# In-place low parts, sixteen landing places and a written placing of every split, in an eight-core decoder trunk

## The chip, the cores and the metric

One Trainium2 chip, all 8 cores, one program on each. Core c computes output rows 128c to 128c+127 and nothing is exchanged between cores: what depends on other rows is computed again on every core. The metric is the device time in microseconds of the slowest core, as a median of runs.

## The reference

Two decoder layers on x (1024 rows, width 1024), float32. Cut to what matters:

```
for i in 0, 1:
    mk, mv = split(mem @ w_mem_kv[i])                 # 256 memory rows, 4 heads of 64
    if i == 0: q, k, v, qm = split(x @ a_w_in)        # 12 heads of 64
               mix = dilated_attention(q, k, v)
    else:      u, v, qm = split(x @ b_w_in)
               mix = gelu(u) * (tril(W_s) . layer_norm(gelu(v)) + b_s)     # "sgu"
    y = concat(mix, memory_attention(qm, mk, mv)) @ w_out[i]
    x = layer_norm(ALPHA * x + y)
    f = (silu(x @ w_gate[i]) * (x @ w_up[i])) @ w_down[i]                  # 2816 wide
    x = layer_norm(ALPHA * x + f)
```

## The kernel before

Every product is made of three fp32r matmuls (helper `three`, L459 to L461): high x high, high x low, low x high, where high is the operand rounded by a ScalarE copy (L436) and low is what is left, by a VectorE subtraction (L441). The weights come in 202 **units** of 128x1024 float32 (512 KB), in the order in which TensorE reads them: x and the memory rows too are units. For each unit SyncE issues a transfer (L416), ScalarE makes the high part, VectorE the low part, and TensorE reads both. A unit is named by its step: `mv 1 1` is the second unit of the values of layer 1's memory, `b n i` the input projection of layer 1 (14 units), `wo L k` the output projection, `g`, `u` and `d` gate, up and down of the feed-forward part ("FFN", 66 units in a layer).

One list, STEPS, gives the order of the work, and each engine's program walks it. Attention of layer 0 is made of steps S (scores), T (turn), A (weighting) and F (fold) for each head, with projections between them. Then come the out projection, `norm 0`, `xturn 0` (the normed rows turned, L932, split again), FFN of layer 0 (steps g, u, hturn, d, the last two d units in `tail 1`), `norm 1`, `xturn 1`, the b steps, `S m1`, `T m1`, `sgu`, `A m1`, `F m1`, `wo 1 *`, `sturn`, `tail 2`, `norm 2`, `xturn 2`, and FFN of layer 1, `tail 3` and `norm 3`. All engines run in order; they wait for each other by semaphores.

Where a unit lies: it lands in a 4 KB wide `raw` slot (4 always, 4 more before the keys, 6 more when the x tiles are dead, 4 more when the value tiles are) and is split into a pair of slots, high and low (4 pairs always, 2 more early, 2 more late). A raw slot is free again when the low part is made, a pair when TensorE has read it. So late in the program 14 units can have landed unsplit and 6 more can lie split: 20 ahead of TensorE. In what step a unit is split is worked out by a greedy rule (`PACE`, L241, and the loop below it), and the high and the low part of one unit stand at the same place in ScalarE's and VectorE's programs: ahead of the step's own instructions in long steps, behind them in those of `SHORT`.

The norms (`norm_dve`, L893) work in halves of 512 columns, as does the turning of the rows (`xturn_pe`, L927), which stands behind all of the fill work (`mk 1 *` behind norm 0, `mv 1 *` behind norm 1). The spatial weights wsT (768 KB) are fetched behind unit `mv 1 1` and masked on GpSimd (L1148).

```
    if s[0] not in SHORT:
        for u in SPLITS[i]:
            split_act(act, u)
    ...
    if s[0] in SHORT:
        for u in SPLITS[i]:
            split_act(act, u)
```

Of the kernel before, what the change touches and what calls it, by code (L numbers as in the profile page):

```python
# [16 lines left out]
P = 128  # L17
# [48 lines left out]
TAIL = 2  # L66

# [68 lines left out]

def units_of(step):
# [29 lines left out]
RAW0, RAW_K, RAW_X, RAW_V = 4, 4, 6, 4  # L167

PAIR0, PAIR_B, PAIR_X = 4, 2, 2
FIRST_NARROW = UNIT_OF["k", 0]  # L170
FIRST_WIDE = UNIT_OF["wo", 0, 4]
IN_RING = [u for u, name in enumerate(UNITS) if name[0] not in ("mem", "x")]


def ring(units, always, early, late):

    slot, before, holder, span = {}, {}, {}, None
    for u in units:
        if span != (u >= FIRST_NARROW) + (u >= FIRST_WIDE):
            span = (u >= FIRST_NARROW) + (u >= FIRST_WIDE)  # L180
            there = list(range(always)) + (list(range(always, always + early)) if u < FIRST_NARROW else [])
            there += list(range(always + early, always + early + late)) if u >= FIRST_WIDE else []
            there.sort(key=lambda i: holder.get(i, -1))
            n = 0
        slot[u] = there[n % len(there)]
        n += 1
        before[u] = holder.get(slot[u])
        holder[slot[u]] = u
    return slot, before


PAIR_SLOT, PAIR_BEFORE = ring(IN_RING, PAIR0, PAIR_B, PAIR_X)
FROM_X = (RAW0 + RAW_K, PAIR0 + PAIR_B)


RELEASED, RELEASES = {}, {}
for _i, _s in enumerate(STEPS):
    for _n, _u in enumerate(units_of(_s)):
        RELEASED[_u] = _i
# [4 lines left out]
def first_use(u):  # L204
    name = UNITS[u]
    if name[0] == "mem":
        return STEP_AT["mk", name[1], 0]
    if name[0] == "x":
        return STEP_AT["v", 0, name[1]]
    if name[0] in ("mv", "v"):  # L210
        return STEP_AT[name[0], name[1], 0]
    if name[0] == "k":
        return STEP_AT["k", name[1], 0]
    if name[0] == "q":
        return STEP_AT["q", name[1]]
    if name[0] == "b":
        return STEP_AT["b", name[1], name[2] // 2 if name[1] == 2 else 0]
    if name[0] in ("g", "u"):
        return STEP_AT[name[:3]]
    return STEP_AT[name] if name in STEP_AT else STEP_AT["tail", 2 if name[0] == "wo" else 2 * name[1] + 1]  # L220


AHEAD = 13
SPLITS = [[] for _ in STEPS]


def free_at(u):

    if UNITS[u][0] == "x":
        return 0  # L230
    if UNITS[u][0] == "mem":
        return STEP_AT["T", NH - 1] + 1 if UNITS[u][1] else 0
    before = PAIR_BEFORE[u]
    if before is None:
        return STEP_AT[LAST_KEYS] + 1 if PAIR_SLOT[u] >= FROM_X[1] else 0
    step = STEPS[RELEASED[before]]
    return RELEASED[before] + (before not in RELEASES or before == units_of(step)[-1] or step[0] == "tail")

PACE = {"q": 4, "g": 4, "u": 4, "b": 3, "v": 2, "mk": 2, "mv": 2, "norm": 1, "xturn": 3, "k": 0, "hturn": 0, "tail": 0,  # L241
        ("A", 10): 2, ("T", 11): 2, ("A", 11): 2, ("F", 5): 0, ("norm", 0): 5, ("xturn", 1): 4, ("b", 0): 6, ("b", 1): 0,
        ("S", "m1"): 2, ("b", 3): 0, ("T", "m1"): 0, ("norm", 2): 0, ("xturn", 2): 5}


def pace(step):
    if step[0] in ("mk", "mv") and step[1]:
        return 0
    return PACE.get(step, PACE.get(step[:2], PACE.get(step[0], 1)))


_latest, _next = {}, len(STEPS)
for _u in reversed(range(len(UNITS))):
    _latest[_u] = _next = min(_next, first_use(_u))
_at = 0
for _u in range(len(UNITS)):
    _at = max(_at, first_use(_u) - (AHEAD if _at else 2), free_at(_u))
    while 0 < _at < _latest[_u] and len(SPLITS[_at]) >= pace(STEPS[_at]):
        _at += 1
    assert _at <= _latest[_u], UNITS[_u]  # L260
    SPLITS[_at].append(_u)

_split_at = {u: i for i, units in enumerate(SPLITS) for u in units}
_free = [0] * (RAW0 + RAW_K) + [STEP_AT[LAST_KEYS] + 1] * RAW_X + [STEP_AT["A", NH - 1] + 1] * RAW_V
_holder = [None] * len(_free)
RAW_SLOT, RAW_BEFORE = {}, {}
for _u in range(len(UNITS)):
    _there = [i for i in range(len(_free)) if not RAW0 <= i < RAW0 + RAW_K or _u < FIRST_NARROW]  # L270
    _i = min(_there, key=lambda i: (_free[i], -1 if _holder[i] is None else _holder[i], i))
    RAW_SLOT[_u], RAW_BEFORE[_u] = _i, _holder[_i]
    _free[_i], _holder[_i] = _split_at[_u], _u
LAST_EARLY = max(u for u in RAW_SLOT if RAW0 <= RAW_SLOT[u] < RAW0 + RAW_K)
# [16 lines left out]
def build(nc, a, out):  # L291
# [20 lines left out]
    R_RAW = region(RAW0 * 4 * KB)  # L312
    R_PAIR = region(PAIR0 * 8 * KB)
# [14 lines left out]

    raw_off = [R_RAW + 4 * KB * i for i in range(RAW0)] + [R_K + 4 * KB * i for i in range(RAW_K)]
    raw_off += [extra + 4 * KB * i for i in range(RAW_X)] + [R_V + (16 + 4 * i) * KB for i in range(RAW_V)]  # L330
    extra += 4 * KB * RAW_X
    pair_off = [R_PAIR + 8 * KB * i for i in range(PAIR0)] + [R_B, R_P] + [extra + 8 * KB * i for i in range(PAIR_X)]
    assert extra + 8 * KB * PAIR_X <= R_RAW
    raws = [at(f"raw{i}", [P, UNIT], F32, off) for i, off in enumerate(raw_off)]
    highs = [at(f"high{i}", [P, UNIT], F32R, off) for i, off in enumerate(pair_off)]
    lows = [at(f"low{i}", [P, UNIT], F32R, off + 4 * KB) for i, off in enumerate(pair_off)]


# [65 lines left out]
    def landed(u):  # L404
        return sem(f"raw_landed{RAW_SLOT[u]}"), 16 * sum(RAW_SLOT[v] == RAW_SLOT[u] for v in range(u + 1))

    def load_unit(sp, u):
        if RAW_BEFORE[u] is not None:
            sp.wait_ge(sem("unit_low"), RAW_BEFORE[u] + 1)
        elif RAW_SLOT[u] >= FROM_X[0] + RAW_X:  # L410
            sp.wait_ge(sem("weighted"), HEAD_AT[NH - 1] + 1)
        elif RAW_SLOT[u] >= FROM_X[0]:
            sp.wait_ge(*group_done(LAST_KEYS))
        name = UNITS[u]
        src = a["xT"][name[1]] if name[0] == "x" else a["memT"][name[2]] if name[0] == "mem" else a["w"][W_AT[name]]
# [37 lines left out]
    def part(u, lo, n):  # L453
        s = PAIR_SLOT[u]
        return highs[s][:, lo:lo + n], lows[s][:, lo:lo + n]
# [27 lines left out]
    def group_pe(pe, g):  # L483
# [3 lines left out]
        for k in range(KT):  # L487
# [30 lines left out]
        mm.then_inc(sem("group_done"), 1)  # L518
# [16 lines left out]
    def group_act(act, g):  # L535
# [9 lines left out]
        if g == ("k", 0, 0):  # L545
            act.wait_ge(sem("unit_low"), LAST_EARLY + 1)
# [308 lines left out]
    halves = (slice(0, 512), slice(512, 1024))  # L855

# [9 lines left out]
    NORM_FILL = ([("mk", 1, t) for t in range(2)], [("mv", 1, c) for c in range(2)], ())  # L866

    def xturn_act(act, i):
        for h in range(2):
            act.wait_ge(sem("x_turned"), 2 * i + h + 1)  # L870
# [440 lines left out]
```

## Time and profile before

| what | value |
| --- | --- |
| median of 3 runs | 513.95 us (513.46 to 516.34) |
| profiled execution | 515.25 us |
| its span (slowest core, core 1) | 513.4 us |
| spans of the 8 cores | 507.9 to 513.4 us |
| TensorE busy, VectorE busy, ScalarE busy | 475.2, 384.1, 310.3 us |
| transfers | 114.76 MB, mean 224 GB/s |

The span counts from the first to the last instruction of the core; the execution's own time is 1.85 us longer. Line numbers are those of the kernel before; a "raw<-w" transfer is a unit's.

### The profile page before, as it was taken

How to read it: one execution, taken by the hardware profiler on the slowest of the kernel's cores; microseconds unless marked ns; L12 is line 12 of the kernel's file. 1: busy time of each engine (PE TensorE's matmuls, PEld its weight loads, DVE VectorE, ACT ScalarE, POOL GpSimd, SP SyncE). 2: the span in 40 equal slices, each digit the busy share in tenths (PEclk: the TensorE clock that was granted, in tenths of full speed). 3: DMA queues.
4: the chain of work that ended last, by engine and by line, in shares of the span. 5: the costliest groups of instructions: out<-in, count | busy, mean ns of one | idle time of the engine just before them, and what ended most of it. 6: DMA issues, size and time to landing. Idle time of an engine off the chain costs nothing.

```text
span 513.4 us, 7062 instructions; the slowest of 8 cores (507.9 to 513.4 us)
## 1 busy us (share of the span) xinstructions
PE 475.2 (93%) x2702; PEld 412.0 (80%) x2702; DVE 384.1 (75%) x491; ACT 310.3 (60%) x407; POOL 22.3 (4%) x15
## 2 busy tenths in 40 slices
PE   5989999999999999877999999996986999999994
PEld 2989888989889998666788888894865778888883
DVE  4755745563455536678998998999786999899985
ACT  3745553443344334666877877657765598878861
POOL 0000000000000000100000300023200000030000
PEclk9899999999999999988999999999997999999998
DMA  8998331232113203899999999999986659999961
GB/s 212 328 330 279 97 120 42 82 107 100 42 45 121 84 0 124 246 323 263 306 312 334 336 311 334 330 335 304 337 298 198 211 159 307 342 330 318 330 221 41
DMA packets 32021, 114.76 MB, mean 224 GB/s; under 512 B 3690, under 2 KB 4074, under 8 KB 31988
## 3 DMA queue, kind: packets, MB, share of 16 engines
q1 hardware_dynamic: 29672, 107.77, 65.1%
q10 hardware_dynamic: 2316, 6.55, 4.0%
q8 instruction: 21, 0.34, 0.3%
q14 instruction: 12, 0.10, 0.1%
HBM read 113.78 MB, written 0.52 MB: 223 GB/s over the span
## 4 chain that ended last, share of the span: by engine, by line
PE 78%; DVE 10%; DMA 4%; ACT 4%; issue 3%; SPq 0%; DVEq 0%; ACTq 0%
PE ps L459 23%; PE ps L460 23%; PE ps L461 23%; DMA raw<-w 4%; DVE low L441 4%; PE ps L754 2%; PE ps L711 2%; ACT high L436 1%; PE ps L994 1%; PE ps L793 1%; PE ps L466 1%; PE ps L652 1%; PE ps L651 1%; DVE K L559 1%; DVE PT L727 1%
## 5 line engine op out<-in xcount | busy, mean ns | idle before, releaser
L441 DVE TENSOR_TENSOR low<-raw,high 128x1024 fp32r<-128x1024 f32 x190 | 231.9, 1264 | 17.7 <-ACT high L436 16.3
L436 ACT ACTIVATE high<-raw 128x1024 fp32r<-128x1024 f32 x190 | 194.5, 1058 | 34.4 <-PE ps L461 25.5
L459 PE MATMUL ps<-high,rTh 128*128 128x512 f32 (+1 forms) x208 | 82.7, 397 | 6.9 <-DVE low L441 4.7
L461 PE MATMUL ps<-high,rTl 128*128 128x512 f32 (+1 forms) x208 | 81.0, 390 | 0.0
L460 PE MATMUL ps<-low,rTh 128*128 128x512 f32 (+1 forms) x208 | 80.9, 389 | 0.0
L459 PE MATMUL ps<-high,xTh 128*128 128x256 f32 (+1 forms) x208 | 62.4, 300 | 5.7 <-DVE low L441 3.9
L461 PE MATMUL ps<-high,xTl 128*128 128x256 f32 (+1 forms) x208 | 61.7, 296 | 0.0
L460 PE MATMUL ps<-low,xTh 128*128 128x256 f32 (+1 forms) x208 | 61.6, 296 | 0.0
L459 PEld LDWEIGHTS ps<-high,rTh 128*128 128x128 f32 x208 | 39.5, 190 | 16.5 <-issue 3.3
L459 PEld LDWEIGHTS ps<-high,xTh 128*128 128x128 f32 x208 | 40.9, 197 | 7.9 <-DVE low L441 4.9
L461 PEld LDWEIGHTS ps<-high,rTl 128*128 128x128 f32 x208 | 39.5, 190 | 8.2
L460 PEld LDWEIGHTS ps<-low,rTh 128*128 128x128 f32 x208 | 39.6, 190 | 7.2
L559 DVE TENSOR_TENSOR K<-ps,K 64x512 fp32r<-64x512 f32 x24 | 16.5, 689 | 34.9 <-ACT K L550 34.7
L459 PE MATMUL ps<-high,hTh 128*128 128x512 f32 (+1 forms) x132 | 42.2, 319 | 0.0
L460 PE MATMUL ps<-low,hTh 128*128 128x512 f32 (+1 forms) x132 | 42.1, 319 | 0.0
L461 PE MATMUL ps<-high,hTl 128*128 128x512 f32 (+1 forms) x132 | 42.0, 318 | 0.0
L460 PEld LDWEIGHTS ps<-low,xTh 128*128 128x128 f32 x208 | 40.9, 197 | 0.9
L461 PEld LDWEIGHTS ps<-high,xTl 128*128 128x128 f32 x208 | 40.9, 197 | 0.6
L459 PE MATMUL ps<-xTh,high 128*128 128x512 f32 x96 | 37.8, 393 | 0.0
L460 PE MATMUL ps<-xTl,high 128*128 128x512 f32 x96 | 37.4, 390 | 0.0
L461 PE MATMUL ps<-xTh,low 128*128 128x512 f32 x96 | 37.4, 390 | 0.0
L550 ACT ACTIVATE K<-ps 64x512 fp32r<-64x512 f32 x24 | 14.2, 593 | 38.2 <-PE ps L461 37.8
(126 smaller groups left out, 729.0 us busy)
## 6 DMA issues: line engine op xcount, KB each, us to landing
raw<-w SPq DMA_DIRECT2D x190, 512.0 KB, 11.8
B<-bias ACTq DMA_DIRECT2D x12, 512.0 KB, 3.7
raw<-xT SPq DMA_DIRECT2D x8, 512.0 KB, 11.7
raw<-memT SPq DMA_DIRECT2D x4, 512.0 KB, 11.4
wsT<-wsT SPq DMA_DIRECT2D x1, 768.0 KB, 18.1
X<-x SPq DMA_DIRECT2D x1, 512.0 KB, 8.5
out<-X SPq DMA_DIRECT2D x2, 256.0 KB, 2.0
folds<-folds ACTq DMA_DIRECT2D x1, 96.0 KB, 10.0
```

The source lines that it names most:

```text
L436: nc.scalar.activation(high, raws[RAW_SLOT[u]][:, :], ACT.Copy).then_inc(sem("unit_high"), 1)
L441: nc.vector.tensor_tensor(low, raws[RAW_SLOT[u]][:, :], high.bitcast(F32), ALU.subtract).then_inc(sem("unit_low"), 1)
L459: nc.tensor.matmul(dst, xh, wh, start=first, stop=False)
L460: nc.tensor.matmul(dst, xh, wl, start=False, stop=False)
L461: return nc.tensor.matmul(dst, xl, wh, start=False, stop=last)
L466: nc.tensor.matmul(bank(b), heads_T[:, 0, :], heads_T[:, :, :], start=True, stop=True)
L550: nc.scalar.activation(key_of(g, hd)[own[hd], :], src[own[hd], :], ACT.Copy).then_inc(sem("key_high"), 1)
L559: ins = nc.vector.tensor_tensor(k[own[1 - hd], :], src[own[hd], :], k[own[hd], :].bitcast(F32), ALU.subtract)
L651: nc.tensor.matmul(dst, Qhh[:, hd, t, :], k, start=True, stop=False)
L652: mm = nc.tensor.matmul(dst, Ql[:, hd, t, :], k, start=False, stop=True)
L711: mm = nc.tensor.transpose(bank(turn_bank(h), P, t * P), Pr[i % 2][:, t * P:t * P + P], ident[:, :])
L754: mm = nc.tensor.matmul(out_slot(h, 0), Vs[h // 4 % 2][:, t, h % 4, :], PT[:, t, :], start=t == 0, stop=t == KT - 1)
```

## The change

It does six things. (1) A unit's low part is written over the unit where it landed: there are `low` slots, in which units land, and `high` slots. LOW_SLOTS and HIGH_SLOTS count them by region: always, in the key region (early), in two early tiles, in the x region, in the value region. A low slot is free again only when TensorE has read the unit. Late there are 7+6+3 = 16 low and 5+4+1 = 10 high slots in the same memory. Units of x land in place, without waiting. (2) Two tables of 406 counts each (HIGHS_AT, LOWS_AT) give, for each place in the programs (ahead of and behind each of the 203 steps), how many units have their high part made there on ScalarE, and how many their low part on VectorE. (3) Norms, the turning of the rows and the last store go by quarters of 256 columns; VectorE makes the low part of quarter 0 behind the centring of quarter 2, and so on. (4) The last fill group of norms 0 and 1 is spread between the turned quarters on TensorE. (5) wsT is fetched behind unit `g 0 2 3`, and its mask is made on VectorE behind step `u 0 3`. (6) TensorE's idle matmuls ahead of norm 2 are 4 calls, where there were 5.

```diff
-RAW0, RAW_K, RAW_X, RAW_V = 4, 4, 6, 4
-PAIR0, PAIR_B, PAIR_X = 4, 2, 2
+LOW_SLOTS = (7, 2, 2, 6, 3)
+HIGH_SLOTS = (5, 2, 2, 4, 1)
+def ring(units, slots):
+    always, in_k, in_b, in_x, in_v = slots
+    early = range(always, always + in_k + in_b)
+    free = [0] * (always + in_k + in_b) + [STEP_AT[LAST_KEYS] + 1] * in_x + [STEP_AT["A", NH - 1] + 1] * in_v
+    slot, before, holder = {}, {}, [None] * len(free)
+    for u in units:
+        there = [i for i in range(len(free)) if i not in early or u < FIRST_NARROW]
+        i = min(there, key=lambda i: (free[i], -1 if holder[i] is None else holder[i], i))
+        slot[u], before[u] = i, holder[i]
+        free[i], holder[i] = (RELEASED[u] if u in RELEASED else STEP_AT["mk", 1, 0]), u
+    return slot, before
+HIGHS, LOWS = spread(HIGHS_AT), spread(LOWS_AT)
...
     def load_unit(sp, u):
-        if RAW_BEFORE[u] is not None:
-            sp.wait_ge(sem("unit_low"), RAW_BEFORE[u] + 1)
+            if before is not None:
+                sp.wait_ge(*(unit_free(before) if before in HIGH_SLOT else (sem("unit_low"), before + 1)))
...
-        nc.vector.tensor_tensor(low, raws[RAW_SLOT[u]][:, :], high.bitcast(F32), ALU.subtract).then_inc(sem("unit_low"), 1)
+        nc.vector.tensor_tensor(low, lands_in(u), high.bitcast(F32), ALU.subtract).then_inc(sem("unit_low"), 1)
...
+        for q in range(QUARTERS):
+            centred_dve(dve, i, q)
+            if q >= 2 and i < 3:
+                turned_low_dve(dve, i, q - 2)
+            normed_dve(dve, i, q)
+        if i < 3:
+            turned_low_dve(dve, i, QUARTERS - 2)
+            turned_low_dve(dve, i, QUARTERS - 1)
...
     def xturn_pe(pe, i):
-        for h in range(2):
-            pe.wait_ge(sem("normed"), 2 * i + h + 1)
-            for t in range(4):
+        for q in range(QUARTERS):
+            pe.wait_ge(sem("normed"), QUARTERS * i + q + 1)
+            for t in range(2):
...
+            if i < 2:
+                group_pe(pe, FILL_LAST[i], range(2 * q, 2 * q + 2))
...
+    def mask_dve(dve):
+        dve.wait_ge(sem("ws_landed"), 16)
+        dve.wait_ge(sem("tril_landed"), 16)
+        nc.vector.tensor_tensor(wsT[:, :, :], wsT[:, :, :], tril[:, :].unsqueeze(1).to_broadcast([P, NH, P]),
+                                ALU.mult).then_inc(sem("ws_masked"), 1)
...
-    AWAKE = {("v", 0, 0): (4, 7), ("T", "m1"): (2, 7), ("norm", 2): (5, 0)}
+    AWAKE = {("v", 0, 0): (4, 7), ("T", "m1"): (2, 7), ("norm", 2): (4, 0)}
...
         for i, s in enumerate(STEPS):
-            if s[0] not in SHORT:
-                for u in SPLITS[i]:
-                    split_act(act, u)
+            for u in HIGHS[2 * i]:
+                split_act(act, u)
...
+            for u in HIGHS[2 * i + 1]:
+                split_act(act, u)
```

What the tables give, at the places of which the prediction speaks (read from the counts; ">" is behind the step, "<" ahead of it):

```
unit            before (both)   high            low
mv 1 1          < d 0 19        > d 0 16        < hturn 0 5
b 0 2, b 0 3    > xturn 1       > xturn 1       > xturn 1
b 2 2, b 2 3    < b 0 0, > qturn 1   > xturn 1  > b 0 0
b 3 0, b 3 1    < b 2 0         < b 0 0         > b 0 0, < b 1 0
b 3 2           < b 2 0         > qturn 1       < qturn 1
b 3 3 to wo 1 7 > S m1 to < sgu > qturn 1       > b 2 0
wo 1 0, wo 1 1  > A m1, > F m1  > b 2 0, < S m1 > b 2 0, > S m1
d 0 21          < d 0 17        < g 0 5         < g 0 5
d 1 17          < g 1 5         < d 1 13        > hturn 1 3
d 1 21          < d 1 16        > d 1 15        > g 1 5
```

## Rows read from the trace of the kernel before

**Rows 1.** The page: span, busy parts, and the chain by engine.

```profile
span 513.4 us, 7062 instructions; the slowest of 8 cores (507.9 to 513.4 us)
...
PE 475.2 (93%) x2702; PEld 412.0 (80%) x2702; DVE 384.1 (75%) x491; ACT 310.3 (60%) x407; POOL 22.3 (4%) x15
...
PE 78%; DVE 10%; DMA 4%; ACT 4%; issue 3%; SPq 0%; DVEq 0%; ACTq 0%
```

**Rows 2.** Busy time of each engine by stage, granted clock, transfers.

```profile
205.00:250.00 45.00, 35.48 (x194) 30.16 (x193) 35.57 (x54) 28.04 (x41) 2.45 (x2) 0.92 0.92 276
250.00:341.00 91.00, 91.00 (x476) 77.88 (x475) 84.02 (x79) 70.70 (x78) 7.36 (x4) 1.00 1.00 328
341.00:385.00 44.00, 36.94 (x207) 30.01 (x205) 38.95 (x57) 29.68 (x45) 8.13 (x3) 0.96 0.95 315
385.00:412.00 27.00, 21.68 (x105) 16.82 (x104) 21.31 (x30) 14.75 (x20) 0.00 (x0) 0.87 0.59 195
412.00:506.00 94.00, 93.73 (x484) 79.94 (x484) 84.22 (x80) 72.91 (x78) 4.14 (x2) 1.00 0.84 274
```

**Rows 3.** Who TensorE waited for: us, times, longest; 205 to 250, then 341 to 414.

```profile
PE ps L754 <- DVE PT L727: 2.9, 2, 2.8
...
PE ps L459 <- DVE low L441: 4.7, 4, 2.9
PE ps L793 <- DVE heads_T L779: 2.4, 1, 2.4
```

**Rows 4.** Unit transfers issued at 319.43, 338.6 and 414.7: us to landing.

```profile
raw<-w SPq DMA_DIRECT2D x1, 512.0 KB, 17.2
raw<-w SPq DMA_DIRECT2D x1, 512.0 KB, 20.5
raw<-w SPq DMA_DIRECT2D x1, 512.0 KB, 4.9
```

**Rows 5.** Order of time: ScalarE high parts late in FFN 0 and 1, last one.

```profile
322.48 1.06 ACT L436 ACTIVATE high<-raw 128x1024 fp32r<-128x1024 f32 x1 [0.47 <-DMA raw<-w]
490.90 1.06 ACT L436 ACTIVATE high<-raw 128x1024 fp32r<-128x1024 f32 x1 [1.08 <-DMA raw<-w]
497.40 1.05 ACT L436 ACTIVATE high<-raw 128x1024 fp32r<-128x1024 f32 x1
```

**Rows 6.** Order of time: hidden turns of TensorE, down matmul, VectorE around the last turn.

```profile
335.02 0.38 PE L994 MATMUL ps<-ident,hid 128*128 128x128 f32 x2
336.06 0.42 DVE L1011 TENSOR_TENSOR hTl<-ps,hTh 128x256 fp32r<-128x256 f32 x1
...
479.49 0.60 PE L994 MATMUL ps<-ident,hid 128*128 128x128 f32 x4
491.01 0.60 PE L994 MATMUL ps<-ident,hid 128*128 128x128 f32 x4
...
496.92 0.39 PE L459 MATMUL ps<-high,hTh 128*128 128x512 f32 x1
```

**Rows 7.** GpSimd's mask, and VectorE's low parts from 349 to 357 (min/median/max ns).

```profile
349.98 4.46 POOL L1148 TENSOR_TENSOR wsT<-wsT,tril 128x1536 f32<-128x1536 f32 x1 [11.05 <-issue]
...
L441 DVE TENSOR_TENSOR low<-raw,high x4: 1212/1220/4497, 349.9 to 356.6; 128x1024 fp32r<-128x1024 f32 x4
```

**Rows 8.** Order of time: VectorE and ScalarE in the b steps and around the sgu.

```profile
366.12 6.56 DVE L441 TENSOR_TENSOR low<-raw,high 128x1024 fp32r<-128x1024 f32 x4 [0.21 <-ACT high L436]
374.10 2.36 DVE L441 TENSOR_TENSOR low<-raw,high 128x1024 fp32r<-128x1024 f32 x2
...
365.02 5.80 ACT L436 ACTIVATE high<-raw 128x1024 fp32r<-128x1024 f32 x6
```

**Rows 9.** Order of time: norm 2 on VectorE (two widths), and the first gate matmul behind it.

```profile
405.97 0.40 DVE L901 SCALAR_TENSOR_TENSOR r<-X,ps 128x256 f32<-128x256 f32 x1
...
407.94 0.75 DVE L909 SCALAR_TENSOR_TENSOR t_norm<-r,mv,gb 128x512 f32<-128x512 f32 x1
...
412.01 0.50 PE L459 MATMUL ps<-high,rTh 128*128 128x512 f32 x1 [0.21 <-DVE rTl L922]
```

More of the change, by code:

```diff
@@ L134, in tail_units @@
     return [UNIT_OF["wo", 1, k] for k in OUT_ORDER[-TAIL:]] if i == 2 else [UNIT_OF["d", i // 2, k] for k in range(FF // P)[-TAIL:]]
+NORM_FILL = ([("mk", 1, t) for t in range(2)], [("mv", 1, c) for c in range(2)])
 def units_of(step):
@@ L192 @@
-PAIR_SLOT, PAIR_BEFORE = ring(IN_RING, PAIR0, PAIR_B, PAIR_X)
-FROM_X = (RAW0 + RAW_K, PAIR0 + PAIR_B)
-RELEASED, RELEASES = {}, {}
+LANDS_IN_RING = [u for u, name in enumerate(UNITS) if name[0] != "x" and name[:2] != ("mem", 0)]
+FILL_LAST = [fill[-1] for fill in NORM_FILL]
+RELEASED, RELEASES, LAST_READER = {}, {}, {}
 for _i, _s in enumerate(STEPS):
     for _n, _u in enumerate(units_of(_s)):
-        RELEASED[_u] = _i
+        LAST_READER[_u] = _s
+        RELEASED[_u] = STEP_AT["xturn", FILL_LAST.index(_s)] if _s in FILL_LAST else _i
@@ L223 @@
[L223 to L243, printed above, removed]
@@ L246, in pace @@
[L246 to L261, printed above, removed]
@@ L265 @@
[L265 to L273, printed above, removed]
@@ L277, in tables, with spread @@
+def spread(counts):
+    at, u = [], 0
+    for n in counts:
+        at.append(range(u, u + n))
+        u += n
+    assert u == len(UNITS) and len(at) == 2 * len(STEPS)
+    return at
+HIGHS, LOWS = spread(HIGHS_AT), spread(LOWS_AT)
 def tables(core):
@@ L327, in build, with slot_offsets @@
     extra = R_X + 24 * KB
[L329 to L336, printed above, removed]
+    def slot_offsets():
+        for parts in zip(LOW_SLOTS, HIGH_SLOTS, (R_RING, R_K, R_B, extra, R_V + 16 * KB)):
+            low, high, start = parts
+            yield [start + 4 * KB * i for i in range(low)], [start + 4 * KB * (low + i) for i in range(high)]
+    low_off, high_off = (sum(offs, []) for offs in zip(*slot_offsets()))
+    assert LOW_SLOTS[3] + HIGH_SLOTS[3] <= 10 and LOW_SLOTS[4] + HIGH_SLOTS[4] <= 4
+    lows = [at(f"low{i}", [P, UNIT], F32R, off) for i, off in enumerate(low_off)]
+    highs = [at(f"high{i}", [P, UNIT], F32R, off) for i, off in enumerate(high_off)]
+    landing = [at(f"landing{i}", [P, UNIT], F32, off) for i, off in enumerate(low_off)]
+    landing_x = at("landing_x", [P, NCORES, UNIT], F32, R_X + 32 * KB)
+    landing_mem = at("landing_mem", [P, 2, UNIT], F32, R_V + 24 * KB)
     Vs = [at(f"Vs{i}", [P, KT, 4, P], F32R, R_V + 16 * i * KB) for i in range(2)]
@@ L486, in group_pe @@
         kind = g[0]
-        for k in range(KT):
+        for k in ks:
             end = (k == 0, k == KT - 1)
@@ L1134, in _ @@
                 load_rows(sp, "gains_landed0", gb, a["ln_mix_g"][0], a["ln_mix_b"][0])
-        for h, cs in enumerate(halves):
-            sp.wait_ge(sem("normed"), 2 * 3 + h + 1)
-            sp.dma_start(out[:, cs], X[:, cs]).then_inc(sem("stored"), 16)
-        sp.wait_ge(sem("stored"), 32)
+        for q in range(QUARTERS):
+            sp.wait_ge(sem("normed"), QUARTERS * 3 + q + 1)
+            sp.dma_start(out[:, quarter(q)], X[:, quarter(q)]).then_inc(sem("stored"), 16)
+        sp.wait_ge(sem("stored"), 16 * QUARTERS)
     @block.gpsimd
@@ L1218, in _ @@
         for i, s in enumerate(STEPS):
-            if s[0] not in SHORT:
-                for u in SPLITS[i]:
-                    split_dve(dve, u)
+            for u in LOWS[2 * i]:
+                split_dve(dve, u)
             if s in GROUP_AT:
```

182 lines of the change are left out of this document (83 added, 99 removed), and 20 rows, old and new, of tables (HIGHS_AT, LOWS_AT).

## The prediction

> **What bounds the kernel now.** I read the page first, then the stages, then who waited for whom, then single transfers and the order of time around them. TensorE is busy for 475 of 513.4 us and carries 78% of the chain [rows 1]. What can be won lies in its gaps, and by stage these are few [rows 2]: 9.5 us from 205 to 250 (end of attention, norm 0), none in FFN 0, 12.4 us from 341 to 412 (norm 1, b steps, sgu, norm 2), 0.3 us in FFN 1. The granted clock falls only where the gaps are, to a mean of 0.92 and 0.87. Most of the gaps end with a VectorE result, and the largest by name, behind norm 1, with the low part of a unit (4.7 us) [rows 3]. So it looks like a question of what stands ahead of what on VectorE, and the tables are made for that.
>
> The second bound is less plain. From 250 to 341 transfers run at share 1.00 and 328 GB/s [rows 2]: 1.60 us for a unit of 0.524 MB. TensorE needs 1.40 us for one: between two hidden turns, 11.5 us apart, lie 8 units [rows 6]. So an FFN eats its lead. `mv 1 1`, issued at 319.43, needs 17.2 us to land, and the unit issued at 338.6 needs 20.5, against 4.9 us from an empty queue [rows 4]; by 322 ScalarE already waits for a landing, and again at 490.9 [rows 5]. Both FFNs end with TensorE just ahead of its supply. Nothing in the change carries fewer bytes.
>
> **The working, part by part**, in the times of the profiled core.
>
> *Tables, 205 to 250.* Low parts no longer stand ahead of the scores and turns of the last two heads. Of the 9.5 us of gaps I take 4 (the waits that end with the PT rows, 2.9 us, and about 1 us elsewhere) [rows 2, 3]; norm 0 is not limiting after that. The first gate matmul would come at 243 instead of 247.
>
> *Transfers through FFN 0.* The queue restarts when the x region is free, at 205. Then seven low slots have landed instead of four raw slots and some pairs, about one unit more (-1.6 us, one unit's price). A short lull near 235 goes when slots come free earlier; bound 0 to -2, I take -0.9. Against that, wsT (0.79 MB) now goes ahead of most of FFN 0: 0.79 / 0.328 = +2.4 us. The sum is about 0: `mv 1 1` lands at 336.6 as before. Its range is -3 to +3, for the window is 16 units where it was 20, and a slot waits for TensorE.
>
> *Order in FFN 0's end.* The low part of `d 0 21` now stands ahead of the last product on VectorE, and that of `mv 1 1` ahead of the last hTl. `d 0 21` landed 3 us before `mv 1 1`, at 333.6; with 1.06 and 1.22 us of splitting and 0.41 of the product the last turn starts at 336.3, before it was 335.0 [rows 6]. The tail follows 3.2 us later, and FFN 0 ends at 342.4 instead of 341.0: **+1.4**, and the 4 us won ahead of it are gone. This is the step of which I am least sure.
>
> *Norm 1 and b.* A quarter pass takes 0.40 us, a half 0.67 to 0.75 [rows 9]. The quarters come at 0.85 us each, the third and fourth with a low part between; with the last turn and a quarter of the fill, b starts 4.95 us behind the first centring, before 5.5. So at 344.55 + 4.95 = 349.5. The mask leaves GpSimd: while it ran for 4.46 us a low part took 4.50 us, not 1.22 [rows 7], so 3.3 us of VectorE come back, just where TensorE waited 2.85 us. On VectorE the mask costs, by length, 1.8 us (1.22 x 1536/1024) in FFN 0, where VectorE is idle for 7 of 91 us [rows 2]; hidden, and if that cover were gone, 1.8 us.
> The Trainium skill (SBUF — State Buffer, "SBUF: two separate sides") calls the port pair of the two engines an exclusive lock for a whole instruction. By that alone up to 4.46 us would come back, 1.2 more than the row gives.
> b 0 and b 1 then run without a wait, 6 units, 8.5 us: 358.1. But ScalarE has ten high parts (0.97 us each [rows 8]) ahead of the query rows, the last for a unit that landed at 359.1 and now at about 357: query rows at 359.8. TensorE waits 1.7 us. Then `b 3 2` is ahead of the low query part on VectorE and behind the query copies (1.6 us) on ScalarE, so `S m1` starts at 365.0, 2.1 us late. The rest of b needs 1.2 + 8.4 us: 374.5. The logits are ready at 371.0, since four low parts stand ahead of them, exponents at 373.1, scaled at 375.6, v normed at 376.8, sgu until 379.7. No low part is between sgu and the head sums; before one stood there (1.22 us). Fold at 382.2, before 387.5. `wo 1 6` starts at 384.7; two units at full clock take 2.8 us, where they took 4.95 in this stage of mean clock 0.87 [rows 2]; `wo 1 0` at 389.4, tail until 398.1 (before 405.9).
>
> *Norm 2.* The last quarter is normed 3.9 us behind the first centring (before 3.0), since two low parts stand ahead of it, and TensorE turns all four ahead of the gate. The gate came 4.07 us behind the centring [rows 9] and would come 4.2. First gate matmul of layer 1 at 404.4: from FFN 0's end 62.0 us instead of 71.0, **-9.0**.
>
> *FFN 1.* With 16 places, `d 1 0` is fetched when the first gate unit is read; before, the transfers restarted at 414.7, 2.7 us behind the gate. One unit fewer in the lead and 1.3 us sooner cancel, so the last unit lands 85.4 us behind the gate, as now (497.4) [rows 4, 5, 9]. But its high part now stands ahead of the hidden copy of turn 4 on ScalarE: 85.4 + 1.06 + 0.58 + 0.68 = 87.7 us, and the first down matmul, which stood at 496.9 (84.9) [rows 6], must wait: **+2.6** with the small steps. Five low parts ahead of product 4 on VectorE give the same (the fifth landed at 80.2 behind the gate). *Last norm:* four quarters **+0.25**; the last store is half as long, which I cost at nothing.
>
> **Sum:** +1.4 - 9.0 + 2.6 + 0.25 = -4.75. The profiled execution, 515.25 us, would be 510.5; the median of before is 1.3 us under that, so 509.2.
>
> **Rivals.** *A: the transfers come earlier* (-3 instead of 0), as slots are asked for sooner. Then FFN 0 ends at 339.4 and the hidden copies wait 2.6 us less or not at all: -4.75 - 3 - 1 to -2.6, about 505. For it: deep queues show that rate and not slots rule. Against it: the rate is the same. *B: the clock.* The new gaps before the query rows and `S m1` let the granted clock fall as it does now (0.87 for 385 to 412 [rows 2]); the 2.1 us on `wo 1 6` and 1 to 2 us in b are not won: 512.5. Quarters with gaps between them speak for it. *C: slower, through the window.* A low slot is held from the issue until TensorE has read the unit, so ring places run out behind each norm and the queue runs empty; units land later by some L in both FFNs, and since their splits stand ahead of hidden copies and products, TensorE pays L twice. -4.75 + 2L is zero at L = 2.4; with L = 4.5 it is +4.25: 517.5. For it: 20 units ahead become 16, and transfers are at share 1.00 already. Against it: the queue is 17 us deep when FFN 0 ends, so it has places to lose. *D:* the extra high places are never used because transfers, not pairs, are short; that is the forecast's FFN part already, and has no price of its own.
>
> **Chances.** Forecast 0.48, A 0.17, B 0.18, C 0.17. A change of 0.5% (2.6 us) is about what a measurement can tell. Faster by more: most of the forecast, A, and a fifth of B: 0.66. Within: most of B, a little of the forecast: 0.16. Slower: C and the worst of the rest: 0.18. The range goes from A (504) over B to 515.5, 1.5 us above no change; C's far half is left out.
>
> **What would show it.** Right: no gap over 1 us behind norm 1; low parts all near 1.22 us at 350; the fold near 382; gaps of TensorE *inside* the ends of both FFNs, ended by hTl, with ScalarE waiting for a landing just before; the gate of layer 1 some 7.6 us earlier, the end only 5. The step on FFN 0 is wrong if its end is at 339 or less. The whole is wrong if transfers pause in FFN 0, or if b's gaps come back with another name.

## The result, and the profile after

The changed kernel takes 521.24 us (519.52 to 522.53), the kernel before, measured beside it, 514.35 us: 1.0126 times, with an interval of 1.0083 to 1.0170. It is slower, where 509.2 us and a gain were forecast. In a later series on another chip the ratio was 1.0045 (1.0014 to 1.0075). In some executions of several kernels, the one before and the changed one (522.53 us) too, pairs of cores are granted a clock of 0.81 for a whole FFN: the ratios leave most such executions out (not the one of 522.53 us, one in e9 and those of e5 to e7), and all stage times below leave such cores out.

The page of the changed kernel, core 6, the slowest:

```profile
span 519.8 us, 7094 instructions; the slowest of 8 cores (512.3 to 519.8 us)
...
PE 474.8 (91%) x2700; PEld 409.7 (79%) x2700; DVE 384.4 (74%) x514; ACT 310.8 (60%) x413; POOL 17.5 (3%) x14
...
PE 63%; DMA 14%; DVE 11%; issue 5%; ACT 5%; SPq 1%; DVEq 0%; ACTq 0%
```

TensorE works as long as before [rows 1]; in the chain 15 points went from it, and transfers rose from 4 to 14%. The stages (columns as in [rows 2]):

```profile
250.00:345.60 95.60, 89.08 (x453) 75.40 (x452) 85.08 (x79) 68.41 (x75) 6.41 (x4) 0.96 1.00 324
345.60:388.00 42.40, 36.43 (x208) 30.58 (x208) 38.77 (x68) 34.46 (x52) 3.71 (x2) 0.96 0.86 277
388.00:412.00 24.00, 19.92 (x103) 15.41 (x103) 19.00 (x32) 12.56 (x19) 0.00 (x0) 0.93 0.52 175
412.00:506.00 94.00, 90.04 (x449) 75.81 (x448) 78.02 (x72) 66.30 (x72) 3.40 (x2) 0.98 0.86 280
```

Before, the two FFN rows had no gap and a clock of 1.00. Now they have 6.5 and 4 us of gaps and a clock under 1. The low parts are in place and none is held up by a mask any longer (VectorE, 353 to 361, against 4497 ns at most in [rows 7]):

```profile
L425 DVE TENSOR_TENSOR low<-landing,high x6: 1217/1218/1226, 354.7 to 360.4; 128x1024 fp32r<-128x1024 f32 x6
```

Who TensorE waited for, from 250 to 345, from 345 to 412, and from 412 on (us, times, longest):

```profile
PE ps L996 <- DVE hid L989: 5.2, 2, 4.5
PE ps L442 <- DVE hTl L1013: 1.3, 2, 1.1
...
PE ps L625 <- DVE Ql L583: 2.4, 1, 2.4
PE ps L932 <- DVE X L915: 2.3, 4, 0.7
PE ps L562 <- ACT Qn L1055: 1.6, 1, 1.6
...
PE ps L442 <- DVE hTl L1013: 2.1, 1, 2.1
PE ps L996 <- DVE hid L989: 1.9, 1, 1.9
```

The largest one in order of time, ScalarE, then VectorE, then TensorE's turn:

```profile
333.85 1.06 ACT L420 ACTIVATE high<-landing 128x1024 fp32r<-128x1024 f32 x1 [0.73 <-DMA landing<-w]
334.81 0.36 ACT L981 ACTIVATE silu<-ps 128x256 f32<-128x256 f32 x1
...
333.15 3.73 DVE L425 TENSOR_TENSOR low<-landing,high 128x1024 fp32r<-128x1024 f32 x2 [0.18 <-ACT high L420]
336.80 0.41 DVE L989 TENSOR_TENSOR hid<-silu,ps 128x256 f32<-128x256 f32 x1
...
337.26 0.69 PE L996 MATMUL ps<-ident,hid 128*128 128x128 f32 x2 [4.46 <-DVE hid L989]
```

The silu, the product and the turn all stand behind unit `d 0 21`, which landed at 333.8 and which TensorE needs only 5 us after the turn. Behind the turn comes what the forecast had in neither FFN: the half clock, for 5 us of 5 (0.50), and again in b, ahead of `wo 1 0` and at the end of FFN 1:

```profile
337.00:342.00 5.00, 4.74 (x16) 4.16 (x17) 5.00 (x6) 3.92 (x5) 0.00 (x0) 0.50 1.01 336
...
369.60:373.00 3.40, 3.40 (x12) 2.90 (x12) 3.40 (x4) 1.77 (x2) 0.00 (x0) 0.50 0.71 237
390.00:393.40 3.40, 3.40 (x12) 2.92 (x13) 3.20 (x3) 1.23 (x2) 0.00 (x0) 0.51 0.00 0
495.90:499.30 3.40, 3.40 (x10) 2.64 (x9) 3.11 (x4) 2.60 (x3) 0.00 (x0) 0.50 0.05 19
```

The same milestones read from each core's trace give the balance. Core 1 is the one that the forecast was worked out on.

| step | forecast | core 1 | mean of 8 cores |
| --- | --- | --- | --- |
| FFN 0's end | +1.4 | +5.1 (341.0 to 346.1) | +4.2 (339.1 to 343.3) |
| from there to the first gate of layer 1 | -9.0 | -6.4 (71.0 to 64.6) | -4.5 (70.0 to 65.5) |
| FFN 1, first gate to end | +2.6 | +6.2 (93.7 to 99.9) | +5.5 (93.7 to 99.2) |
| last norm | +0.25 | +0.6 | +0.6 |
| sum | -4.75 | +5.5 | +5.8 |

### The profile page after: what moved, and what is told of

Its sections match the earlier page's. It is cut to its first block, busy times and chain, and to the rows that moved or that the text cites. A ratio compares the mean times of both kernels' runs of the same rounds, so it can differ in the third digit from the quotient of the medians.

```text
span 519.8 us, 7094 instructions; the slowest of 8 cores (512.3 to 519.8 us)
## 1 busy us (share of the span) xinstructions
PE 474.8 (91%) x2700; PEld 409.7 (79%) x2700; DVE 384.4 (74%) x514; ACT 310.8 (60%) x413; POOL 17.5 (3%) x14
## 4 chain that ended last, share of the span: by engine, by line
PE 63%; DMA 14%; DVE 11%; issue 5%; ACT 5%; SPq 1%; DVEq 0%; ACTq 0%
PE ps L442 18%; PE ps L443 18%; PE ps L444 18%; DMA landing<-w 14%; ACT high L420 3%; DVE low L425 2%; PE ps L736 2%; PE ps L693 2%; SPq L391 1%; DVE st L887 1%; DVE r L884 1%; DVE X L915 1%; DVE PT L709 1%; PE ps L775 1%; DVE t_norm L905 1%
## 5 line engine op out<-in xcount | busy, mean ns | idle before, releaser
L425 DVE TENSOR_TENSOR low<-landing,high 128x1024 fp32r<-128x1024 f32 x190 | 229.0, 1252 | 21.9 <-ACT high L420 21.5
L420 ACT ACTIVATE high<-landing 128x1024 fp32r<-128x1024 f32 x190 | 194.6, 1055 | 50.0 <-DMA landing<-w 39.0
L444 PE MATMUL ps<-high,xTl 128*128 128x256 f32 (+1 forms) x208 | 60.6, 291 | 0.0
L442 PE MATMUL ps<-high,hTh 128*128 128x512 f32 (+1 forms) x132 | 43.5, 329 | 3.4 <-DVE hTl L1013 3.4
L442 PEld LDWEIGHTS ps<-high,xTh 128*128 128x128 f32 x208 | 39.7, 191 | 7.5 <-DVE low L425 3.8
L443 PEld LDWEIGHTS ps<-low,xTh 128*128 128x128 f32 x208 | 39.8, 191 | 0.9
L444 PEld LDWEIGHTS ps<-high,xTl 128*128 128x128 f32 x208 | 39.8, 191 | 0.6
```

Of the source, the lines that this page charges most:

```text
L420: nc.scalar.activation(split_into(u)[0], lands_in(u), ACT.Copy).then_inc(sem("unit_high"), 1)
L425: nc.vector.tensor_tensor(low, lands_in(u), high.bitcast(F32), ALU.subtract).then_inc(sem("unit_low"), 1)
L442: nc.tensor.matmul(dst, xh, wh, start=first, stop=False)
L443: nc.tensor.matmul(dst, xh, wl, start=False, stop=False)
L444: return nc.tensor.matmul(dst, xl, wh, start=False, stop=last)
```

## The experiments

Three theories of the lost time in the FFNs. **Order:** the new places put high and low parts ahead of silu, product and hidden copies, and these then wait for landings. **Window:** 16 landing places instead of 20 make units land later. **Clock:** the gaps cost little, the half clock behind them costs the rest. All stage times of the experiments, mean over the cores, in us (first gate, FFN 0, to `b 0 0`, to the fold, to the gate of layer 1, FFN 1, last norm; "last turn to end" is in FFN 0):

```
kernel                first g  FFN 0  turn-end  to b   to fold  to gate  FFN 1  norm 3  span
before                 245.3   93.8     6.1      7.7    37.9     24.4    93.7    7.7   510.5
the change             241.4  101.9     7.9      7.5    34.6     23.3    99.2    8.3   516.3
e1 old places          246.2   95.9     6.4     11.3    33.8     24.8    94.4    8.4   514.7
e2 old ends            241.5   97.0     6.4     12.7    34.1     23.9    94.0    8.3   511.5
e3 mask alone          245.8   95.4     6.4      8.2    34.3     24.2    94.0    7.7   509.5
e4 awake ends          240.9  100.2     6.6      7.8    34.3     23.1    99.0    8.3   513.6
e5 base (4 cores)      240.3   95.1     6.1     11.9    33.6     23.8    93.9    8.3   506.8
e6 (4 cores)           240.8   96.7     6.2     11.5    34.1     24.1    94.6    8.3   510.0
e7 (2 cores)           239.4   95.2     6.3     11.5    33.1     24.4    94.6    8.3   506.4
e8 (6 cores)           240.6   95.3     6.3     10.1    33.6     23.4    93.8    8.4   505.1
e9 the change again    240.0   99.9     7.7      7.5    34.4     23.5    97.0    8.3   510.6
e10 = e2 (6 cores)     239.5   95.1     6.2     13.0    34.6     23.9    93.9    8.3   508.3
e11 = e8               240.7   95.2     6.3     10.0    33.8     22.8    93.7    8.3   504.4
e12 = e3               244.4   94.0     6.2      7.7    33.8     23.9    93.7    7.7   505.2
```

The first two rows are of the first series. e1 to e4 ran in one series, e5 to e8 in another, e9 to e12 in a last one, each on a chip of its own; rows of different series differ by the chip too. The changed kernel alone has a ratio of 1.0126 in the first series and 1.0045 in the last, so ratios are safest compared within a series.

**e1, old places.** The changed kernel, with both tables filled from the old places: in-place parts, 16 landing places, quarters and mask stay.

```
 HIGHS_AT, LOWS_AT: every unit at the place that the kernel before gives it, high and low the same
```

> The changed kernel in all but its tables: every unit's high and low part is made where the kernel before made them. My theory (placing): the changed kernel loses at the ends of both FFNs because splits of units that have not landed stand ahead of the hidden copy and product. Then its four long gaps (4.5 us before the last turn of FFN 0, 2.1 and 1.9 us in FFN 1) are gone, an FFN takes 94 to 95 us from first gate to last down matmul instead of 98 to 105, the b steps lose their gain again in part, and the time is 512 to 516 us (ratio to before 0.997 to 1.004). Rival (window): 16 landing places instead of 20 make units late whatever the placing; then gaps of 2 us or more stay at the FFN ends, ended by a low part or a hidden product, and the time is 518 us or more (ratio over 1.007).

Measured: 518.47 us, 1.007 (1.0052 to 1.0088). The total is the rival's (518 us or more), the stages are the placing theory's. The FFNs are nearly cured (95.9 and 94.4) with the small window in place. e3 below has the same places and the same mask in the same series, but 20 landing places, and takes 95.4 and 94.0: so the window costs at most some 0.5 us in each. The last unit landed 86.9 us behind the gate of layer 1, as late as in the changed kernel, and under the old places that cost FFN 1 next to nothing. `d 0 21` landed at 336.2 in the mean, 4.1 us later than in the kernel before; most of this e3 has too (335.1), so the window can account for 1.1 us of it. Norm 1 became the dearer one, 11.3 us where e3 has 8.2.

**e2, old places at the two FFN ends alone**, units `d 0 12` to `mv 1 1` and the last 16 of layer 1 (`b 0 0` and `b 0 1` shift by a place with them: 33 units' places differ).

```
 d 0 21    high and low < d 0 17    (change: both < g 0 5)
 d 1 17    high and low < g 1 5     (change: < d 1 13, > hturn 1 3)
 d 1 21    high and low < d 1 16    (change: > d 1 15, > g 1 5)
```

> The changed kernel, with only the units d 0 12 to mv 1 1 and g 1 4 2 to d 1 21 split at their old places, all others as in the new tables. Placing theory: both FFN ends are cured (5 us each on the slowest core), the gain in the b steps stays: 510 to 512 us, ratio 0.991 to 0.996, faster than both kernels. Window theory: units still land 2 us late against TensorE, the second FFN takes 96 us or more, 515 to 518 us.

Measured: 516.09 us, 1.0015 (1.0001 to 1.0029), short of the 0.991 to 0.996 expected. By the ratios of two series 5.7 of 6.5 us come back with 33 units' places. FFN 1 is back at 94.0, where the window theory has 96 or more; FFN 0 ends at 338.6 instead of 343.3. The last series has both kernels on one chip (e9 and e10): FFN 0 99.9 and 95.1 us, FFN 1 97.0 and 93.9. From the landing of the last unit to the end of FFN 1 pass 8.0 us, 12.3 in the changed kernel, 8.7 before. That is order, measured. What it gives back stands ahead of norm 1: with the old places the low parts of `mv 1 0`, `mv 1 1`, `b 0 0` and `b 0 1` come just ahead of the norm's sums (VectorE, core 3):

```profile
337.41 5.46 DVE L427 TENSOR_TENSOR low<-landing,high 128x1024 fp32r<-128x1024 f32 x4 [0.47 <-ACT high L422]
342.79 0.68 DVE L886 SCALAR_TENSOR_TENSOR r<-X,ps 128x512 f32<-128x512 f32 x1
```

TensorE waits for the first quarter:

```profile
PE ps L934 <- DVE X L917: 4.3, 1, 4.3
```

The stage takes 12.7 us where it took 7.5; 2.4 of them are lost to half clock.

**e3, the mask alone**, in the kernel before: wsT fetched behind `g 0 2 3` and masked on VectorE behind `u 0 3`.

```
-                sp.dma_start(wsT[:, :, :], a["wsT"]).then_inc(sem("ws_landed"), 16)
+            if name == ("g", 0, 2, 3):
+                sp.dma_start(wsT[:, :, :], a["wsT"]).then_inc(sem("ws_landed"), 16)
```

> The kernel before with one part of the change: wsT fetched behind g 0 2 3 and masked on VectorE behind u 0 3, not on GpSimd. Theory (the port): the low part of 4.5 us behind norm 1 takes 1.22 us, the gap of 2.85 us and the clock fall behind it go; 510.5 to 512.5 us, ratio 0.993 to 0.997. Rival (transfers): 0.79 MB more ahead of FFN 0's units, 2.4 us, is what that FFN has to spare, so its end or the mask's 1.8 us on VectorE takes the gain back: ratio 0.998 to 1.003.

Measured: 512.61 us, 0.9955 (0.9939 to 0.9971), faster. The stage from `b 0 0` to the fold goes from 37.9 to 34.3: this one edit brings all that the whole change has there (34.6; on one chip, e12 has 33.8 and e9 34.4). The price is seen too, for 2.4 us of transfer: FFN 0 takes 95.4 us here and 94.0 in e12, before 93.8. The mask in its new place, the low parts at 351 to 362, and TensorE's wait at the last turn (core 6):

```profile
L1017 DVE TENSOR_TENSOR wsT<-wsT,tril 128x1536 f32<-128x1536 f32 x1 | 1.8, 1752 | 0.0
...
L441 DVE TENSOR_TENSOR low<-raw,high x8: 1218/1218/1226, 351.3 to 361.6; 128x1024 fp32r<-128x1024 f32 x8
...
PE ps L994 <- DVE hid L987: 2.1, 1, 2.1
```

The Trainium skill (SBUF — State Buffer, "SBUF: two separate sides") has the port pair of VectorE and GpSimd as an exclusive lock held for a whole instruction. The trace of the kernel before agrees for the mask: on all eight cores the low part of 4.5 us ends 1.07 to 1.09 us behind the mask (355.52 and 354.44 on core 1), so VectorE waited the mask out and then did its own work. With the mask gone from GpSimd no low part of this stretch is over 1.23 us.

GpSimd's partition broadcasts still slow low parts, by less. In the trace of the kernel before, the 1407 low parts that no GpSimd instruction overlaps take 1.21 to 1.23 us, and the 97 beside a broadcast up to 2.19 (median 1.58). In the changed kernel two broadcasts (2.9 us from 333.04 on core 6) lie beside the two low parts at 333.15, which take 3.73 us instead of 2.35. The last turn pays for it: where the low part of `d 0 21` took 1.23 us (cores 0, 4 and 7) the turn stands 2.7 us behind the landing, where it took 1.40 to 1.93 the turn stands 2.9 to 3.4 behind, by the same difference on each core. That is 0.3 us in the mean.

```profile
333.04 2.90 POOL L869 PARTITION_BROADCAST sgb<-sgb  x2 [48.07 <-DMA sgb<-sgu_ln_b]
```

**e4, awake ends.** The changed kernel with idle matmuls in the gaps at the FFN ends.

```diff
-    AWAKE = {("v", 0, 0): (4, 7), ("T", "m1"): (2, 7), ("norm", 2): (4, 0)}
+    AWAKE = {("v", 0, 0): (4, 7), ("T", "m1"): (2, 7), ("norm", 2): (4, 0), ("hturn", 0, 5): (4, 3), ("d", 1, 12): (2, 3), ("hturn", 1, 4): (2, 3)}
```

> The changed kernel with idle matmuls put into its FFN-end gaps (4 calls ahead of the last turn of FFN 0, 2 ahead of d 1 12, 2 ahead of the turn of product 4 in layer 1; a call takes 0.9 us). Theory (clock): the gaps cost more than their length because the granted clock falls behind them (8.3 to 8.7 us from the last turn to FFN 0's end, where it was 6.0): that stretch comes back to 6.0 to 6.5, FFN 1 is 1.5 us shorter, and the time is 517 to 518.5 us (ratio 1.005 to 1.009). Rival: the stretch is long because the last units are late, not because of the clock; then it stays over 8 us with the clock at 1.0, and the time is 521 us or more.

Measured: 518.79 us, 1.0075 (1.0058 to 1.0092), as the clock theory has it. By the ratios that is 2.6 us of the 6.5, but the two intervals touch and the two kernels ran on different chips; the stages show less. Order stays, the clock holds (core 4, windows over both FFN ends):

```profile
333.00:341.00 8.00, 6.75 (x34) 4.76 (x33) 7.46 (x7) 6.36 (x8) 2.90 (x2) 1.00 1.04 342
485.00:500.00 15.00, 14.30 (x74) 11.69 (x75) 11.71 (x13) 9.35 (x10) 0.00 (x0) 1.00 0.58 199
```

The last turn to the end of FFN 0 takes 6.6 us instead of 7.9. FFN 1 gains only 0.2 of the 1.5 us expected, though no half clock is left in it; the last unit still lands 87.0 us behind the gate, and the end comes 12.0 us after that. So the clock is a part, and order is the larger one.

**e5, base for the next three**: e2, with `b 0 0` and `b 0 1` split behind norm 1's own work, to take 2 of the 4 low parts from ahead of its sums.

```
 b 0 0, b 0 1    high and low > norm 1    (e2: high < d 0 19 and > d 0 19, low < d 0 19)
```

> As e2_old_ends, and the first two b units are split behind norm 1 (in e2 their low parts, of units still landing, stood ahead of norm 1's sums, and from FFN 0's end to the first b matmul it took 12 to 13 us instead of 7.5). Placing theory: that stretch is back at 7.5 to 9 us, nothing else moves, 511 to 513 us, ratio 0.992 to 0.996. Rival: the stretch is long because of the quarters with their fill between (8 us from the first centring in e1 too); then it stays at 10 us or more and the time over 514 us.

Measured: 527.73 us, 1.0202 (1.0145 to 1.0259), all of it pairs at 0.81: in the profiled execution spans of 524 to 526 us on four cores, 504 to 509 on the others. On these, the way to `b 0 0` is 11.9 us, hardly less than 12.7, and not the 7.5 to 9 of the theory; the rival holds, which had 10 or more, from the quarters: TensorE now waits 1.4 us for the low part of `b 0 0` and still 3.4 us for quarters. The waits of the changed kernel ahead of the query rows are gone (8.8 us from `b 0 0` to the query turn, 10.5 in e2), for ScalarE has fewer high parts ahead of them.

**e6, the fill group ahead of all turned quarters**, not spread between them.

```diff
-                if s not in FILL_LAST:
-                    group_pe(pe, s)
+                group_pe(pe, s)
...
-            if i < 2:
-                group_pe(pe, FILL_LAST[i], range(2 * q, 2 * q + 2))
```

> As e5_base, with the last fill group of norms 0 and 1 again wholly ahead of the turned quarters. Theory A: spread fill leaves TensorE idle ahead of the first quarter, the granted clock falls and the fill runs at half speed between the quarters; fill ahead makes norm 1 and norm 0 0.5 to 2 us shorter each, 1 to 3 us less than e5_base. Theory B (the reason for spreading): the turned rows come later behind 6 us of fill, and the first matmul behind norm 0 and 1 is 0.5 to 1 us later; 1 to 2 us more than e5_base.

Measured: 534.48 us, 1.0405 (1.0348 to 1.0463), pairs at 0.81 in all executions. On the others: 11.5 us to `b 0 0` (e5 11.9) and 34.1 to the fold (33.6). Spread fill is not what makes norm 1 long. Theory A is out: the undisturbed cores' spans are 3.2 us longer than e5's (510.0 and 506.8), of which 1.6 us lie in FFN 0.

**e7, b's order**: high parts of two units and low parts of five made later.

```
 b 3 0, b 3 1             high > b 0 0
 b 3 2                    low  > qturn 1
 wo 1 6, wo 1 7, wo 1 0   low  > S m1
 wo 1 1                   low  > b 3 0
```

> As e5_base, with the b steps' splits taken from ahead of what TensorE waits for: high parts of b 3 0 and b 3 1 behind the query rows, the low part of b 3 2 behind the low query part, the low parts of wo 1 6 to wo 1 2 behind the logits of m1. Theory: the gaps of 1.6 us (before the query turn) and 2.4 us (before S m1) go; the fold comes 2.5 to 4 us sooner after the first b matmul than in e5_base (34 us), and the time is 2.5 to 4 us less. Rival: the chain from the logits or the gelu to the fold has its own length and the wait moves there; less than 1 us is won.

Measured: 525.4 us, 1.0224 (1.0191 to 1.0257), again with pairs at 0.81; two cores were left. The wait for `Ql` fell from 2.9 to 2.1 us and the stage to the fold from 33.6 to 33.1. 2.5 to 4 us were expected, so the rival holds (less than 1). With two cores, half a microsecond is not settled.

**e8, low parts of the quarters behind the last quarter**, where two stood among them.

```diff
             centred_dve(dve, i, q)
-            if q >= 2 and i < 3:
-                turned_low_dve(dve, i, q - 2)
             normed_dve(dve, i, q)
         if i < 3:
-            turned_low_dve(dve, i, QUARTERS - 2)
-            turned_low_dve(dve, i, QUARTERS - 1)
+            for q in range(QUARTERS):
+                turned_low_dve(dve, i, q)
```

> As e5_base, with all four low parts of a norm's quarters behind the last normed quarter instead of between. Theory: the last quarter is normed 0.7 us sooner, TensorE turns it sooner, and since it turns all four ahead of the next matmul, norm 2 is 0.5 to 0.7 us shorter, norms 0 and 1 the same or a little longer: 0.5 us less than e5_base, within its noise. Rival: the first low part comes later than the last turn and takes its place as what is waited for: no difference.

Measured: 519.01 us (515.94 to 526.59), pairs at 0.81 in each execution, so no ratio. On the six other cores of the profiled execution the way to `b 0 0` is 10.1 us instead of 11.9, and the span 505.1. The gain came in norm 1, not in norm 2, where it was expected (23.4 us from the fold to the gate, e5 23.8).

**e9 to e12: the change, e2, e8 and e3 again, side by side on a third chip**, to tell what belongs to the kernels and what to the 0.81.

> The changed kernel, unaltered, beside the two cures and the mask alone on one chip. The whole-FFN low clock (granted 0.81 for some 100 us) was so far seen in five of the eight cores of the old-ends kernel with two further units moved, and in none of the changed kernel. Theory (the low clock comes to a program whose TensorE has had little rest; the changed kernel's gaps at the FFN ends are such a rest): no core of the changed kernel is granted 0.81, and it is again 1.009 to 1.016 times the time of the kernel before. Rival (the 0.81 belonged to the chip of that series, or comes to any kernel): the changed kernel has cores at a mean clock of 0.95 or below in half of its runs if the others on this chip have them.

Measured: 515.65 us, 1.0045 (1.0014 to 1.0075). Both readings of the 0.81 fail in part: no core of the profiled execution had it, but in 2 of its 12 executions a pair of cores had a mean clock of 0.94 to 0.96 (and in the first series one of four, 522.53 us, had a pair at 0.92, which the expectation overlooks). The ratio is below what was expected, and units landed earlier here: `d 0 21` at 329.3 in the mean (332.4 in the first series), the last unit 85.1 us behind the gate (86.9). FFN 1 takes 97.0 us, not 99.2, FFN 0 99.9, not 101.9. Half clock takes 0.2 us of FFN 1 here and took 1.7 there.

> The kernel with the old places at the two FFN ends alone, which keeps a pause of some 4 us in norm 1. Theory (rest protects): most runs at a mean clock of 0.97 or more on every core, and 1.000 to 1.005 times the time before. Rival (the chip decides): the same share of low-clock cores as the kernel with the quarter lows moved behind, in the same series.

Measured: 529.14 us, one execution of eight free of 0.81, at 511.78. The theory that a pause in norm 1 protects falls: of the four kernels of this series this one has the longest, and it was hit most often.

> The kernel with the old places at the FFN ends, the low parts of b's first columns behind norm 1, and the quarters' low parts behind the last quarter. Theory: cores without the whole-FFN low clock run 500 to 508 us where the kernel before runs 504 to 513 on the same chip, and at least two cores of most runs have a mean clock of 0.96 or below, so that the whole is 1.00 to 1.02 times the time before. Rival (the 0.81 belonged to the other chip): no core below 0.97 and the whole at 0.985 to 0.99.

Measured: 509.1 us, **0.9899 (0.9867 to 0.9932)**, the fastest kernel here, faster than both. Of 6 executions 2 had pairs at 0.81, not most of them as expected, and in the four others all cores run 500 to 508 us. Its four stages from 250 on (core 3):

```profile
250.00:337.00 87.00, 87.00 (x455) 74.41 (x454) 81.71 (x76) 67.08 (x74) 5.82 (x4) 1.00 1.00 329
337.00:381.00 44.00, 36.05 (x215) 30.11 (x214) 43.01 (x73) 36.84 (x56) 6.14 (x3) 1.00 0.97 326
381.00:405.00 24.00, 20.60 (x100) 15.94 (x100) 17.90 (x29) 12.24 (x18) 0.00 (x0) 0.86 0.51 176
405.00:500.00 95.00, 94.06 (x486) 80.06 (x486) 80.15 (x81) 67.97 (x75) 2.46 (x2) 1.00 0.84 277
```

FFN 0 is whole again (87.00 of 87 us at 1.00), FFN 1 too but for the edges of the window, and the earlier start (240.7 against 245.3) is kept. From the kernel before it still loses 2.3 us in norm 1.

> The kernel before with only the mask moved to VectorE and its table fetched early. If the gain of the first series holds on another chip: 0.993 to 0.998 times the time before. If it was that chip's: 0.999 or above. The rest theory says nothing against it, since it keeps the pause of 2.4 us ahead of the fold and the 7 us at half clock behind it.

Measured: 510.65 us, 0.9938 (0.9916 to 0.996): the gain of the mask holds on another chip.

## Why the prediction was wrong

*What stood.* These mechanisms came as written: the first gate at 243.1 on core 1 (forecast 243), low parts of 1.22 us beside no mask, gaps inside the ends of both FFNs ended by hid and hTl (of which the forecast sized the wait, not what follows it), ScalarE waiting for a landing just before, 1.6 us ahead of the query rows (forecast 1.7), 2.4 us ahead of `S m1` (2.1), the last turn 3.0 us behind the landing of `d 0 21` (forecast 2.7). `mv 1 1` landed at 337.4 on core 1 (forecast 336.6). Transfers went on at share 1.00 through FFN 0, and no wait of over 1 us was left behind norm 1 itself. The fold came at 388.3 on core 1, the forecast's 382.2 missed by 6.1, of which 3.7 are FFN 0's.

*What failed: three terms of the sum, by size.* In the mean of the cores the sum misses by 10.5 us: 2.8 in FFN 0's end, 4.5 between the FFNs, 2.9 in FFN 1, 0.3 in the last norm. The gain between the FFNs was half of what was forecast, and the price of the order at the two FFN ends was more than twice as high (9.7 us for 4.0).

*The order in FFN 0's end: mis-sized.* +1.4 was forecast, +5.1 and +4.2 came. Three terms were missed. (1) The tail behind the last turn was taken at its old length, 6.1 us; in the mean it took 7.9 and on core 1 8.7. There a 3.3 us gap lies ahead of it, and the half clock with it, a mean of 0.52 from 336.2 to 343. All eight cores have a gap of 3.0 to 4.5 us here. Core 7 kept its clock, and its tail took 6.8 us; four cores had 3.4 us of half clock and a tail of 7.6 to 7.7, three had 6.8 us of it and 8.3 to 8.8. e4 has 6.6 once TensorE is kept awake. (2) The step was worked out on core 1 alone, whose last turn stood 1.4 us behind the landing of `d 0 21`; in the mean of the eight it was 1.0, so a turn tied to the landing, now 3.0 behind it, costs the others more: 2.0 us in the mean. (3) `d 0 21` landed 0.3 us later in the mean, 0.7 on core 1. The mean's 4.2 is 1.8 of tail, 2.0 of the turn and 0.3 of landing.

*FFN 1: mis-sized too.* +2.6 forecast, +5.5 in the mean. The last unit landed 86.9 us behind the gate where no change from 85.1 was forecast (+1.8), and the end came 12.3 us behind it where 8.7 and the forecast's 2.6 give 11.3 (+1.0). e2 puts the sum on the places: 94.0 with the same window. On the third chip, with landings 85.1 behind the gate, FFN 1 took 97.0, near the 96.3 forecast.

*From FFN 0's end to the gate: the largest miss.* -9.0 forecast, -4.5 in the mean. 1.0 of it is again core 1, which had 71.0 to lose where the mean had 70.0. 1.9 lies between `b 0 0` and the fold (34.6, forecast 32.7), 1.4 of it ahead of the sgu, in a piece of 13.2 us that was put at 11.8 at full clock. 1.1 lies between fold and gate, where two units were put at full clock (4.7 us for their piece; 5.9 in the mean). In both pieces a stretch of 3.4 us at half clock stands in the rows above; stretch by stretch the half clock takes 1.5 us from the first stage and 1.1 from the second. The remaining 0.4 is norm 1.

*The rivals.* B, the clock, came where it was looked for, in b and at `wo 1 6`: 2.6 us, where 3 to 4 were put. It also came where nobody looked, at the FFN ends, with 2.1 and 1.7 us (of the second, e4 wins back 0.2). C, slower through the window, gave the right sign. Its landings were late by 0.3 us in FFN 0 and 1.8 in FFN 1, under the 2.4 from which it decides, and e1 and e2 with the same 16 places have FFN 1 at 94.4 and 94.0. So C is not the cause by itself; but with the new places a late landing is paid for, and in FFN 1 it is 1.8 of the 5.5 us. A did not come: nothing landed earlier. Two slips of the working change nothing: by its own sum C's far end is 518.2 us (513.95 + 4.25), not 517.5, and 11.5 us over 8 units is 1.44, of which the turn is the rest above 1.40.

*What stays open.* Which of the 33 moved places at the FFN ends carries most was not taken apart. Nor was it settled why norm 1 takes 10 to 13 us in all versions with quarters and the old FFN ends, where the changed kernel needs 7.5; there, the low parts of the first b units are made while TensorE waits in FFN 0, which is argued and not shown. The traces point at the quarters, change (3). e1 and e3 have every split at the same place and the same mask, and norm 1 takes 11.3 us with quarters and 8.2 with halves (e12: 7.7): from the first turned piece to the last pass 4.1 us in e1 and 1.3 in e3. They differ in the slots and the fill's place too; e6 shows that the fill is not it. No run has halves and the new tables together.

## What to carry to other kernels

A split that stands ahead of an activation or a product in an engine's program makes that step wait for the split's transfer. Where transfers run at share 1.00, place the splits of the last units behind the steps that TensorE needs first, even if the engine is idle for it.

Price a new gap on TensorE as the gap plus the slower matmuls behind it, and look for it in stages that had no gap before. A stage that turns from being bound by TensorE to being bound by landings must be worked out on every core, since cores differ in their slack.

A change of six parts can lose as a whole and hold parts that win: the mask alone is worth 0.5%, and the change with old places at the FFN ends, `b 0 0` and `b 0 1` split behind norm 1 and the quarters' low parts moved is worth 1.0%.

## What the runs showed of the hardware

A clock of 0.81 for a whole FFN, beside the half clock. Core 0 and core 3 of the same execution of e10, over FFN 1:

```profile
417.00:512.00 95.00, 94.88 (x438) 81.95 (x436) 68.70 (x68) 57.04 (x63) 2.46 (x2) 0.81 0.77 253
...
405.00:498.00 93.00, 93.00 (x482) 78.96 (x480) 79.47 (x76) 67.21 (x73) 3.40 (x2) 1.00 0.86 283
```

Core 0 gets 438 matmuls done in 95 us, core 3 gets 482 in 93; FFN 1 takes 105.7 and 93.9 us. It began at 410 to 417 us in most cases, at 251 and 354 in some, and took both cores of a pair (0 and 1, 2 and 3, and so on). The kernel before had it in none of 11 executions on one chip, in 3 of 23 and 2 of 22 on two others; e10 in 7 of 8, and e2, the same kernel on another chip, in 3 of 12; e11 in 2 of 6. Versions that start FFN 1 early with few gaps had it more often, but not in proportion, and what sets it off stays open.

The Trainium skill (TensorE: Matmul & The Clock Gate, "Part 1: The HAM clock gate") names a current limiter of 13/16, which is 0.81, that takes a whole die once three of its cores run dense matmuls. The number agrees with these rows; the rest does not here: in the execution above cores 0 and 1 were at 0.81, and cores 2 and 3 of the same die at 1.00, with all four at work.
